# History of a hybrid decoder layer: 52 of 112 blocks of shard products copied out of their banks by ScalarE in bf16, and weighted and summed two at a time by VectorE

### What is the reference?

```python
def s5_mixer(u, ...):                       # 64 groups x 16 channels, 64 complex states each
    uf = u.astype(jnp.float32).reshape(bsz, seq, SSM_GROUPS, SSM_GROUP)
    lam = lax.complex(a_re, a_im)
    dt = jnp.exp(log_dt)[:, None]
    a_bar = jnp.exp(lam * dt)
    b_bar = ((a_bar - 1.0) / lam)[..., None] * b_mat
    bu = jnp.einsum('bsgh,gph->bsgp', uf.astype(jnp.complex64), b_bar)
    a_seq = jnp.broadcast_to(a_bar, bu.shape)
    _, states = lax.associative_scan(_scan_combine, (a_seq, bu), axis=1)
    y = jnp.einsum('bsgp,ghp->bsgh', states, c_mat).real + d * uf
    ...
h = rmsnorm(x, norm_mix_g)
z = h @ w_in                                # z[..., :1024] is u
```

### Which lines change?

Blocks 0 to 29 and 90 to 111 are "paired". ScalarE copies each from its bank to SBUF as bf16 (`vevict`), right behind the eviction of the unit k that the block belongs to, into one of two buffers that hold two blocks each; this copy frees the bank. VectorE takes two blocks at once (`vpair`): one product of 2048 elements with WT and WB, three adds by halves, and a reduce of the last 16 columns. The other 60 blocks are read as before. The fold matrix moves to another place and is loaded later, the buffers' first and last uses wait for GpSimd's work in the same place, and the waits for the end of all blocks count both kinds.

```diff
+        foldm = A(104, 512, F32).rearrange("p (n q) -> p n q", n=4)
+        Vb = A(112, 2048).rearrange("p (b g f) -> p b g f", b=2, g=8)
+        prod = A(116, 2048).rearrange("p (x f) -> p x f", x=16)
+        WTB = A(16, 16384).rearrange("p (v g f) -> p v g f", v=2, g=64)
...
+        def paired(b):
+            return b < 30 or b >= 90
...
             def vblock(b):
...
-                if b >= 2:
-                    e.wait_ge(s_tr, b - 1)
+                if b >= 2 and paired(b - 2):
+                    e.wait_ge(s_vbe, b - 2 - singles_before(b - 2) + 1)
+                elif b >= 2:
+                    e.wait_ge(s_tr, singles_before(b - 2) + 1)
...
+            def vevict(b):
+                j = b - singles_before(b)
+                e.wait_ge(s_vb, b + 1)
+                if b == 0:
+                    e.wait_ge(s_pc, 2 * (16 - NWT))
+                if j >= 4:
+                    e.wait_ge(s_vp, j // 2 - 1)
+                if b == 90:
+                    e.wait_ge(s_ca, 16)
+                e.activation(out=Vb[:, (j // 2) % 2, 4 * (j % 2):4 * (j % 2) + 4], in_=bank[4 + b % 2].rearrange("p (g f) -> p g f", g=4), func=AF.Copy).then_inc(s_vbe, 1)
+
+            def vevicts(k):
+                v0, v1 = vplan(k)
+                for b in v0 + v1:
+                    if paired(b):
+                        vevict(b)
...
                     evict(k)
+                    vevicts(k)
...
             square(30)
             square(31)
+            vevicts(56)
             e.wait_ge(s_rq, 1)
...
             for k in range(56, 64):
                 evict(k)
+                if k > 56:
+                    vevicts(k)
...
+            def vpair(b):
+                sh, b16 = divmod(b, 16)
+                m = pairs_before(b)
+                g8 = slice(4 * b16, 4 * b16 + 8)
+                e.wait_ge(s_vbe, 2 * m + 2)
...
+                elif m:
+                    e.wait_ge(s_vs, m)
+                e.tensor_tensor(out=prod.rearrange("p (v g) f -> p v g f", v=2), in0=Vb[:, m % 2].unsqueeze(1).broadcast_to([128, 2, 8, 128]), in1=WTB[:, :, g8], op=ALU.mult).then_inc(s_vp, 1)
+                e.wait_ge(s_vp, m + 1)
+                for w in (64, 32, 16):
+                    V(e.tensor_tensor(out=prod[:, :, 0:w], in0=prod[:, :, 0:w], in1=prod[:, :, w:2 * w], op=ALU.add))
+                    mine()
+                e.tensor_reduce(out=ABv[:, :, sh, g8], in_=prod[:, :, 0:16].rearrange("p (v g) f -> p v g f", v=2), axis=AX.X, op=ALU.add).then_inc(s_vs, 1)
+
             def vread(b):
+                if paired(b):
+                    if b % 2:
+                        vpair(b - 1)
+                    return
```

More of the change, by code:

```diff
@@ L177, in build @@
         SH = A(60, 896, F32).rearrange("p (v s g) -> p v s g", v=2, s=7)
-        foldm = A(112, 512, F32).rearrange("p (n q) -> p n q", n=4)
+        foldm = A(104, 512, F32).rearrange("p (n q) -> p n q", n=4)
+        Vb = A(112, 2048).rearrange("p (b g f) -> p b g f", b=2, g=8)
+        prod = A(116, 2048).rearrange("p (x f) -> p x f", x=16)
+        WTB = A(16, 16384).rearrange("p (v g f) -> p v g f", v=2, g=64)
         xo = [A(o_, 4096) for o_ in (80, 88, 96, 184)]
@@ L262, in build @@
         s_cst, s_cstb, s_cols, s_pH, s_pG, s_BH, s_misc = S("cst"), S("cstb"), S("cols"), S("pH"), S("pG"), S("BH"), S("misc")
-        s_init, s_sA, s_sV, s_gA, s_gV = S("init"), S("smallA"), S("smallV"), S("rowsA"), S("rowsV")
+        s_sA, s_sV, s_gA, s_gV = S("smallA"), S("smallV"), S("rowsA"), S("rowsV")
         s_row, s_lrow, s_trow = S("rowt"), [S("lrow%d" % i) for i in range(3)], [S("trow%d" % i) for i in range(3)]
         s_e1, s_eA, s_Eh = S("e_angle"), S("e_trig"), S("Eh")
-        s_P, s_Bb, s_WT, s_WB, s_u = S("P"), S("Bbar"), S("WT"), S("WB"), S("u")
+        s_Bb, s_WT, s_WB, s_u = S("Bbar"), S("WT"), S("WB"), S("u")
         s_wp = S("WB_in_banks")
@@ L299, in vplan, with pairs_before, singles_before @@
             return [], []
+        def paired(b):
+            return b < 30 or b >= 90
+        NPAIR = sum(paired(b) for b in range(112)) // 2
+        NSINGLE = 112 - 2 * NPAIR
+        def pairs_before(b):
+            return sum(paired(x) for x in range(b)) // 2
+        def singles_before(b):
+            return b - sum(paired(x) for x in range(b))
+        s_vbe, s_vp, s_vs = S("vblock_in_sbuf"), S("vpair_weighted"), S("vpair_summed")
         s_t2 = [S("t2_%d" % i) for i in range(3)]
@@ L303, in build @@
         s_ch, s_X, s_T, s_Q, s_Y, s_gel = S("chain"), S("X"), S("T1"), S("Q"), S("Y"), S("gelu")
-        s_ln, s_wm, s_wmd, s_st, s_rt, s_rn, s_zn, s_zp = S("lnrows"), S("wmT"), S("wm_done"), S("stats"), S("rstdA"), S("rstd"), S("zn"), S("zp")
+        s_ln, s_wm, s_wmd, s_st, s_rt, s_zn, s_zp = S("lnrows"), S("wmT"), S("wm_done"), S("stats"), S("rstdA"), S("zn"), S("zp")
         s_glw, s_gl, s_gt, s_gp, s_gm, s_gs, s_gss = S("gluw"), S("glu"), S("gate"), S("gated"), S("mixed"), S("gsq"), S("gsum")
@@ L381, in sp @@
                 e.dma_start(out=T2_d[i], in_=U2[i % 2]).then_inc(s_sp2[i % 2], 16)
-            e.dma_start(out=A(112, 512, F32), in_=fold_d[:, :]).then_inc(s_fold, 16)
+            e.wait_ge(s_z, 56)
+            e.wait_ge(s_sq, 28)
+            e.dma_start(out=A(104, 512, F32), in_=fold_d[:, :]).then_inc(s_fold, 16)
             e.wait_ge(s_sp1[0], 64)
@@ L388, in sp @@
             e.wait_ge(s_spE, 16)
-            e.wait_ge(s_tr, 112)
+            e.wait_ge(s_tr, NSINGLE)
+            e.wait_ge(s_vp, NPAIR)
             e.dma_start(out=UWa.rearrange("p (u f) -> p u f", u=8), in_=T1_d.rearrange("u p f -> p u f")).then_inc(s_UW, 16)
@@ L480, in pool @@
                         e.wait_ge(s_R, 1)
+                        if i == 0:
+                            e.wait_ge(s_vp, pairs_before(90))
                         if i == 1:
@@ L769, in ztr @@
                 else:
-                    e.wait_ge(s_tr, 112)
+                    e.wait_ge(s_tr, NSINGLE)
+                    e.wait_ge(s_vbe, 2 * NPAIR)
                 for g in range(8):
@@ L775, in fold @@
             def fold():
-                e.wait_ge(s_tr, 112)
+                e.wait_ge(s_tr, NSINGLE)
+                e.wait_ge(s_vs, NPAIR)
                 e.wait_ge(s_fold, 16)
@@ L1456, in dve @@
             P_ = A(152, 1024, F32).rearrange("p (v f) -> p v f", v=2)
-            e.tensor_tensor(out=P_, in0=P_, in1=magP.unsqueeze(1).broadcast_to([128, 2, 512]), op=ALU.mult).then_inc(s_P, 1)
-            e.wait_ge(s_P, 1)
+            V(e.tensor_tensor(out=P_, in0=P_, in1=magP.unsqueeze(1).broadcast_to([128, 2, 512]), op=ALU.mult))
             mine()
@@ L1536, in otree @@
                     e.tensor_tensor(out=accO, in0=accO, in1=sq_[:, 0:1024], op=ALU.add).then_inc(s_tree, 1)
-            def vread(b):
+            def vpair(b):
                 sh, b16 = divmod(b, 16)
-                e.wait_ge(s_vb, b + 1)
+                m = pairs_before(b)
+                g8 = slice(4 * b16, 4 * b16 + 8)
+                e.wait_ge(s_vbe, 2 * m + 2)
                 if b == 0:
@@ L1545, in vread @@
                     e.wait_ge(s_WB, 8)
-                if b >= 2:
-                    e.wait_ge(s_tr, b - 1)
+                if b == 90:
+                    e.wait_ge(s_tr, NSINGLE)
+                elif m:
[6 more added lines that the diff above has]
+                e.tensor_reduce(out=ABv[:, :, sh, g8], in_=prod[:, :, 0:16].rearrange("p (v g) f -> p v g f", v=2), axis=AX.X, op=ALU.add).then_inc(s_vs, 1)
+            def vread(b):
+                if paired(b):
[3 more added lines that the diff above has]
+                sh, b16 = divmod(b, 16)
+                ns = singles_before(b)
+                e.wait_ge(s_vb, b + 1)
+                if ns == 0:
+                    e.wait_ge(s_vs, pairs_before(b))
+                if ns >= 2:
+                    e.wait_ge(s_tr, ns - 1)
                 for q in range(4):
```

### Where does the old version spend its time?

The page is one execution under the profiler, slowest core; times in us unless marked ns, Lnnn a source line. Parts: engine busy times, 40 slices in busy tenths (PEclk is TensorE's granted clock), DMA queues, the critical chain, the costliest instruction groups (busy, mean ns, idle before and its releaser), DMA issues.

```text
span 1708.4 us, 27346 instructions; the slowest of 8 cores (1699.7 to 1708.4 us)
## 1 busy us (share of the span) xinstructions
PE 1598.0 (94%) x8400; PEld 766.3 (45%) x8400; DVE 1213.6 (71%) x3496; ACT 659.9 (39%) x843; POOL 362.7 (21%) x506
## 2 busy tenths in 40 slices
PE   2788989999998999899999999999999999999995
PEld 0334444555455555444444444444444444444442
DVE  6456779889766457546368987777777677777877
ACT  3766555455451227553364420044002420044212
POOL 5000007666300033745600000000000000000100
PEclk9899999999999999999999999999999999999998
DMA  9854334455672635376634555555555555555835
GB/s 153 149 104 91 59 69 94 110 122 127 126 122 50 124 81 124 54 121 197 97 65 75 89 85 88 86 90 86 92 85 93 85 89 87 87 87 87 135 63 197
DMA packets 48491, 171.88 MB, mean 101 GB/s; under 512 B 6176, under 2 KB 8672, under 8 KB 43232
## 3 DMA queue, kind: packets, MB, share of 16 engines
q0 software_dynamic: 29856, 125.75, 45.0%
q1 hardware_dynamic: 18496, 44.39, 8.5%
HBM read 278.25 MB, written 17.60 MB: 173 GB/s over the span
## 4 chain that ended last, share of the span: by engine, by line
PE 83%; DVE 6%; DMA 4%; issue 3%; ACT 2%; POOL 1%; SPq 0%; DVEq 0%; ACTq 0%; POOLq 0%
PE PA L1025 22%; PE PB L1025 20%; PE PA L720 19%; PE PA L921 5%; PE PA L762 4%; PE PA L726 3%; DMA arena<-w_hist 3%; PE PA L895 2%; PE PB L648 1%; DMA arena<-slabs 1%; PE PB L921 1%; DVE arena L1551 1%; DVE arena L1390 1%; PE PA L1069 1%; PE PA L1060 1%
## 5 line engine op out<-in xcount | busy, mean ns | idle before, releaser
L1025 PE MATMUL PA<-arena 128*128 128x512 bf16 x1792 | 394.3, 379 | 3.0 <-DVE arena L1911 1.4
L720 PE MATMUL PA<-arena 128*128 128x512 bf16 x1728 | 394.3, 382 | 0.5 <-ACT arena L1150 0.5
L1025 PE MATMUL PB<-arena 128*128 128x512 bf16 x1664 | 365.3, 379 | 2.2 <-DVE arena L1812 1.5
L1025 PEld LDWEIGHTS PA<-arena 128*128 128x128 bf16 x1792 | 175.2, 98 | 215.7 <-issue 6.5
L1551 DVE SCALAR_TENSOR_TENSOR arena<-PB,arena 128x128 bf16<-128x128 f32 x896 | 195.8, 286 | 87.9 <-PE PB L648 87.4
L1025 PEld LDWEIGHTS PB<-arena 128*128 128x128 bf16 x1664 | 162.7, 98 | 199.0 <-issue 3.2
L720 PEld LDWEIGHTS PA<-arena 128*128 128x128 bf16 x1728 | 165.6, 98 | 186.1 <-issue 7.0
L1911 DVE TENSOR_TENSOR arena<-arena,PA 128x512 f32<-128x512 f32 x184 | 119.1, 682 | 36.1 <-PE PA L1025 30.1
L1515 DVE TENSOR_TENSOR arena<-arena 128x2048 bf16<-128x2048 bf16 (+1 forms) x96 | 106.2, 1107 | 31.3 <-ACT arena L1135 23.8
L762 PE MATMUL PA<-arena 128*128 128x512 bf16 x512 | 118.6, 386 | 4.2 <-DVE arena L1573 4.2
L1321 ACT ACTIVATE arena<-PA 128x512 f32<-128x512 f32 x16 | 9.3, 584 | 290.8 <-PE PA L1025 290.8
(11 more groups left out here) (250 smaller groups left out, 2014.8 us busy)
## 6 DMA issues: line engine op xcount, KB each, us to landing
arena<-slabs POOLq DMA_DIRECT2D x146, 512.0 KB, 5.2
arena<-xp POOLq DMA_DIRECT2D x31, 1024.0 KB, 10.2
arena<-w_uv POOLq DMA_DIRECT2D x4, 2048.0 KB, 16.8
arena<-xT SPq DMA_DIRECT2D x16, 512.0 KB, 13.8
yT<-arena SPq DMA_DIRECT2D x32, 256.0 KB, 2.5
tab<-arena SPq DMA_DIRECT2D x8, 768.0 KB, 11.6
arena<-tab SPq DMA_DIRECT2D x8, 768.0 KB, 5.5
arena<-w_hist POOLq DMA_DIRECT2D x4, 1024.0 KB, 31.6
```

The costliest lines, as they stand in the source:

```text
L720: i = e.matmul(bank[2 * (k % 2) + h], lhsT=xr[n % 4][:, 2048 * cc + 128 * kk:2048 * cc + 128 * kk + 128], rhs=Wssm[:, kk, 512 * h:512 * h ...
L1025: o = e.matmul(bank_of(u, m), lhsT=w_[:, i, :], rhs=X[:, i, :], start=(first and i == 0), stop=(i == 7), skip_group_check=not first)
```

### How fast was the old version?

| | before |
|---|---|
| median of the runs | 1711.25 us |
| the profiled execution: span of its slowest core | 1708.4 us (cores: 1699.7 to 1708.4) |
| median span of die 0, die 1; their granted clock | 1705.5, 1704.2 us; 0.979, 0.978 |
| busy: PE, DVE, ACT, POOL | 1598.0, 1213.6, 659.9, 362.7 us |
| 150 to 200 us: PE, DVE, ACT busy; granted clock | 46.28, 33.58, 24.73 of 50 us; 0.93 |
| 200 to 250 us | 44.13, 42.68, 29.05 of 50 us; 0.96 |
| 350 to 400 us | 49.82, 43.63, 26.27 of 50 us; 1.00 |
| 500 to 525 us | 19.07, 16.36, 10.18 of 25 us; 0.86 |
| one half unit of 16 matmuls 128x512, at full clock | 3.62 us |
| VectorE add of 2048, of 1024 bf16 elements (no POOL beside it) | 1.22, 0.69 us |

### What was expected?

Around the blocks the kernel was taken as bound by TensorE, which waits for little. Terms of minus 6, plus 4.5, plus 2 and plus 8 less 2 were summed as plus 6 or 7 of 1711, given as 1716 us, range 1702 to 1728.

### Faster or slower?

Run time went up by 1.8%.

The changed kernel takes 1.0176 times the time of before (95% interval 1.0164 to 1.0189): 1741.68 us against 1712.37 in medians of six runs each. That is 30 us more, beyond the upper end of the forecast range.

A forecast was written before the change was run, and what follows sets the result against it.

The forecast's parts named there:

- block 98: Wait of 5.9 us: ScalarE copies block 96 about 4 us sooner, after its last square; low clock goes too: minus 6.
- block 30: Wait of 5.3 us: block 28's copy comes behind angle step, norm's factor and an eviction, near 253 instead of 248: plus 4.5.
- VectorE gains nothing: VectorE's block reads: 3.5 us a pair now, an estimated 3.4 in the new form.
- In six units with three blocks the last block waits 1.4 us: Last block needs the first's bank, whose copy follows the unit's eviction: about 1.4 us a unit, plus 8 in all.
- The 2 us of small waits: Small waits that go, taken off the plus 8 for six units with three blocks: less 2.
- The table that block 12 waits for comes 2 us later: Wait of 3.3 us for a table: its ScalarE part starts after three more copies of 0.58 us each: plus 2.
- the 2.1 that the forecast put behind each wait: Low clock behind each of three long TensorE waits: half a unit took about 2.1 us more, 5.75 against 3.62.
- The rival named in the forecast: VectorE, relieved, starts angle rows earlier; every long wait goes with its low clock: minus 21, 1690 us; no separate chance given.

### Why was the prediction wrong?

Forecast was 1716 us, 5 more than before, in a range of 1702 to 1728; measured were 1741.68 us, 30 more. (The forecast's own terms add up to plus 6 or 7, which is 1717 or 1718 us and not 1716.) **The main cause**: TensorE gets the banks of the 52 blocks back only after a ScalarE copy that stands in ScalarE's order behind the unit's eviction, the norm factor, a square or an angle step. TensorE's waits before blocks grew from 18.2 to 44.4 us, 37.7 us of them for a copy. Shown by taking the cost alone: the kernel before, with unused copies put at those places, took 1.0005 times its time, and once the banks waited for these unused copies, 1.0128 times, 22 us more, with nothing changed on VectorE. In the changed kernel, copying one block per unit ahead of the eviction, with all copies and pairs kept, gave 19 us back. The other 8 of 30 us are, as the remainder, what comes with VectorE's pairs. They take no more busy time (1213.6 before, 1208.1 us after) but wait for the copies too, and the traces read as if the delays of the two engines feed each other; this part was read from traces and not isolated.

**The step that failed**: the forecast moved the release of each bank and left every other time of VectorE and ScalarE as in the trace of before. So block 98 was to gain 6 us and gained almost nothing, the wait before block 26 was put at nothing, the first unit with blocks at 1.4 us at most, and block 30 came out too small. Each counted with the half unit behind it: block 98 gave minus 0.4 us instead of minus 6, the first unit plus 6.9 (4.31 of wait and 2.54 of low clock), block 26 plus 5.8 (4.66 and 1.12), block 30 plus 7.5 instead of 4.5. These four are 20 to 21 of the 23 to 24 us between the forecast's sum and the 30 us measured.

Point by point:

- *VectorE gains nothing* (a pair 3.4 us against 3.5 for two reads): right. 3.57 us were measured, and its busy time went from 1213.6 to 1208.1 us.
- *In six units with three blocks the last block waits 1.4 us*: right in mechanism, a little small. Six waits of 1.62 to 1.68 us came, 9.8 us together. The 2 us of small waits that were to go did go (0.50, 1.08 and 0.44 us in units 10 to 13).
- *The table that block 12 waits for comes 2 us later*: right, 5.21 us against 3.28. But the half unit behind it had already taken 6.32 us before, 2.7 more than at full clock and not the 2.1 that the forecast put behind each wait; after, it took 5.82.
- *Block 30, plus 4.5*: the mechanism was right and the size was not: 12.98 against 5.27 us, plus 7.7. The forecast counted ScalarE's way from the angle rows to block 28's copy. From the table load to block 30 it took 6.9 us (268.37 to 275.25), against 1.8 when VectorE freed the bank (246.33 to 248.09), which is plus 5.1. The other 2.6 is that the table load itself came later beside TensorE's work: 9.7 us after the start of the last half unit before the wait (258.66), against 7.1 before the change (239.21). VectorE and ScalarE hand the angle tables to and fro, and these hand-overs had moved; which of them weighs how much was not isolated. In the kernel before with the banks waiting for unused copies, and VectorE's work as before, this wait was 11.1 us.
- *Block 98, minus 6*: this failed. 5.37 us were left of 5.9, and the low clock stayed. The forecast moved the release of the bank and kept all other times fixed. But the timelines show the square ahead of the copy itself late. Before:

```profile
509.28 3.62 ACT L1135 ACTIVATE arena<-arena 128x4096 bf16<-128x4096 bf16 x1 [0.35 <-DVE arena L1536]
```

  After:

```profile
533.48 1.23 DVE L1599 TENSOR_TENSOR arena<-arena 128x2048 bf16<-128x2048 bf16 x1 [3.83 <-ACT arena L1189]
...
539.05 0.69 DVE L1583 TENSOR_TENSOR arena<-arena 128x1024 bf16<-128x1024 bf16 x1
...
539.84 3.62 ACT L1161 ACTIVATE arena<-arena 128x4096 bf16<-128x4096 bf16 x1 [3.02 <-DVE arena L1583]
543.36 1.07 ACT L1189 ACTIVATE arena<-PB 128x512 bf16<-128x512 f32 x2
...
544.08 0.58 PE L672 MATMUL PB<-arena 128*128 128x128 bf16 x4 [5.37 <-ACT arena L1189]
```

  VectorE's pair waits 3.83 us for ScalarE's copies, so VectorE's sum of a piece (L1583) is late, so ScalarE's last square waits 3.02 us for it (0.35 before), and the copy stands behind that square. Read so, the gain went round in a circle through both engines. With the copy put ahead of that square, block 98 waited no more, though 3.8 us and a low clock came behind it, at the sum of the last piece.
- *Block 26 was not in the forecast at all*: 4.66 us came, and 1.1 us of low clock behind it. The copy of block 24 stands behind the first angle step, and ScalarE waits there for VectorE:

```profile
236.85 1.06 ACT L1259 ACTIVATE arena<-arena 128x1024 f32<-128x1024 f32 x1 [4.32 <-DVE arena L1448]
...
244.33 1.12 ACT L1176 ACTIVATE arena<-PA,t_rc 128x1024 bf16<-128x1024 f32 x1
245.34 1.08 ACT L1189 ACTIVATE arena<-PB 128x512 bf16<-128x512 f32 x2
246.08 0.59 PE L672 MATMUL PB<-arena 128*128 128x128 bf16 x4 [4.66 <-ACT arena L1189]
```

  With the banks waiting for unused copies and VectorE as before there was next to no wait from block 22 to 28 (0.5 us in all). With block 24 read by VectorE again the wait was still 3.39 us, now for VectorE. So the bank behind ScalarE does not make this wait by itself: it takes a VectorE that is late by its own waits for copies, and ScalarE waiting for it. The forecast looked for ScalarE's long waits in the trace of before, where this step had 0.4 us, and took it for harmless.
- *The first unit with blocks*: counted with 1.4 us at most; 4.31 us came, with a low clock behind (6.16 us for the half unit). There the copy stands behind a table load of 1.28 us and the norm factor as well.

The rival named in the forecast, 21 us faster by an earlier VectorE, had no ground: VectorE was not relieved (1213.6 us busy, then 1208.1), and its pairs waited 83.3 us for copies.

The Trainium skill, in "PSUM — Partial Sum Buffer", section "Engine vs sequencer instructions", says: "ScalarE/VectorE/GpSimdE queues are strict FIFO." By that rule the copy of block 28 can't start before the angle step ahead of it, however long its block has been done. The trace agrees: block 28's matmuls end at about 255.1 us, its copy starts at 274.5 us, and ScalarE idles 10.7 us of that for the DMA of the angle rows.

What stays open is how much of the last 8 us each of the hand-overs holds, and what the change would do with its copies at the best places. With the copy of one block per unit ahead of the eviction and four of the 52 blocks (24, 25, 28, 29) read by VectorE again, the ratio was 1.0024, 4 us more than before, the least that was measured for a form of the change.

### What carries over to other kernels?

Who copies a bank out decides where in that engine's order the bank comes free: list what stands ahead of the copy in that order (evictions, table loads, waits for DMA or another engine) for each bank, before you count busy time; here 29 us of extra copies at the same places cost at most 3 us (ratio 1.0005), and with the banks waiting for them the cost was 22 us. When two engines hand work to each other, a delay that one gets from the other can come back, so forecast a gain only after moving all that depends on both. An engine whose busy share is 40%, as ScalarE's here, can still be the wrong one to hold a bank.

### What did the runs show of the hardware?

What a wait of TensorE costs beyond itself went here by whether it was short or long. In the timelines of the kernels before and after and of the experiments, the half unit behind each wait of 1.5 to 2.2 us before a block took 3.61 to 3.63 us (where the trace holds all of its 16 matmuls), as at the full clock of 2.4 GHz; from 152 to 177 us after the change, with three waits of 1.62 to 1.68 us, the granted clock was 1.00. Behind waits of 3.3 to 13.0 us it took 4.74 to 6.38 us, partly at 1.2 GHz (5.26 to 5.30 behind 3.39, 3.59 and 4.12 us; 4.74 behind 4.66; 5.50 behind 12.98; the granted clock of that last stretch, 275.2 to 281.0 us, was 0.63), and among these the longest wait did not cost the most. So five such waits after the change, where the half units behind them took 10.0 us more than at full clock, against three before with 7.0, add some 3 us to the 26 us of longer waits.
